# Attention output computed transposed, with the softmax denominator broadcast by a matmul, in place of a final transpose pass

## The chip, the cores and the metric

One Trainium2 chip, all 8 cores. Each core runs the same program on one batch element (SEQ 2048, D_MODEL 1024). The time is the device time of the slowest core, in microseconds (us).

## The reference

Four layers, each a mixer and a SwiGLU feed-forward, both with modulated RMS norms and a residual. Half of the mixer is causal forgetting attention with 8 heads of 64, the other half a depthwise convolution. The part that the change touches:

```
s = einsum('bqhd,bkhd->bhqk', q_blk, k) * scale        # scale = 64 ** -0.5
s = s + c_blk[..., None] - cum_k                       # cum = cumsum(log_sigmoid(f_logit + b_f))
s = where(k_pos <= q_pos, s, -inf)
p = softmax(s, axis=-1)
attn = einsum('bhqk,bkhd->bqhd', p, v)
...
return concatenate([attn, u], axis=-1) @ w_o           # u: convolution branch
```

## The kernel before

Activations are kept feature-major (features on the partitions, tokens along the free axis), so that each projection is a matmul with the weights stationary. A small tracker (`op`, `dma`) records for each buffer the last writer and the readers and puts semaphore waits ahead of an instruction; each engine executes its instructions in the order in which the program issues them. The stages of a layer are separated by barriers: input projection (L414), the chain for the cumulated forget logits (L457), attention (L467), convolution (L538), output projection (L583), feed-forward (L619).

Attention loops over 8 heads and, within each, over 4 query blocks of 512 (i = 0 to 3). A block has 4i + 4 key tiles of 128. For each key tile `s_tile` computes the transposed score (keys on the partitions, queries along the free axis) in one of two PSUM banks by two or three matmuls: L493 (64 rows of q and k), on the four diagonal tiles L497 (the causal mask, 128 columns), and L499 (6 rows that add the forget bias). Diagonal tiles have 512, 384, 256 and 128 query columns. ACT's L502 then takes the exponential into one of four bf16 buffers `ptb`. `pv_tile` comes one tile later in program order: for each 128 queries one matmul L510 with the probabilities stationary and the 65 columns of `va` (64 values and a column of ones, which gives the softmax denominator) moving, accumulated in PSUM banks 2 to 5. At the end of a block the vector engine takes the reciprocal of the denominator, one element per partition (L522), and scales the 64 columns by it into `otok`, tokens on the partitions (L523).

Since the output projection wants features on the partitions, a last pass (L527 to L536) transposes `otok` by 256 matmuls against the identity in all four layers (64 a layer), four to a PSUM bank, and evacuates each bank into `qT`, alternately by ACT (L318) and by the vector engine (L323). After the barrier the vector engine builds the diagonal matrices of the convolution (L541), and its matmuls (L549) follow.

Of the kernel before, what the change touches and what calls it, by code (L numbers as in the profile page):

```python
# [7 lines left out]
F32 = mybir.dt.float32  # L8
BF16 = mybir.dt.bfloat16
U8 = mybir.dt.uint8  # L10
AF = mybir.ActivationFunctionType
ALU = mybir.AluOpType
# [4 lines left out]
NH = 8  # L17
# [16 lines left out]
class Tracker:  # L34
# [61 lines left out]
    def op(self, eng, fn, r=(), w=(), mark=False):  # L96
        e = self.E[eng]
        need = self._deps(eng, r, w, False)
        ins = self._emit(e, need, fn)
        idx = e["n"]  # L100
        e["n"] += 1
        e["last"] = ins
        if e["am"] or mark:
            ins.then_inc(e["sem"], 1)
            e["marks"].append(idx)
        tok = ("e", eng, idx)
        for res in r:
            res.r[eng] = tok
        for res in w:
            res.w = tok  # L110
            res.r = {}
        return ins
# [44 lines left out]
def build(NL, dbg=False, stop=99):  # L157
# [20 lines left out]
    def at(name, shape, dt, off=None):  # L178
        nb = int(np.prod(shape[1:])) * (4 if dt == F32 else 2)
        if off is None:  # L180
            off = cur[0]
            cur[0] += (nb + 31) // 32 * 32
            assert cur[0] <= base + ARENA, (name, cur[0] - base)
        return nc.alloc_sbuf_tensor_at(name, list(shape), dt, offset=off)

    xT = at("xTs", [128, 8, T], F32)
    h_off = cur[0]
    hT = at("hT", [128, 8, T], BF16)
    r3_off = cur[0]
    qT = at("qT", [128, 4, T], BF16)  # L190
    k_off = cur[0]
    kT = at("kT", [128, 4, T], BF16)
    va = at("va", [128, 16, NH, 65], BF16)
# [9 lines left out]
    ident = at("ident", [128, 128], BF16)  # L203
    ones_b = at("ones_b", [128, 128], BF16)
# [8 lines left out]
    rec = at("rec", [128, 8], F32)  # L213
# [4 lines left out]
    hF32 = at("hF32", [128, 8, 1024], F32, off=h_off)  # L218
    diag = at("diag", [128, 4, CK, 128], BF16, off=h_off)
    ptb = [at("ptb%d" % i, [128, 512], BF16, off=h_off + i * 1024) for i in range(4)]  # L220
    otok = at("otok", [128, 16, 512], BF16, off=h_off + 4096)
    cumq = [at("cumq0", [6, T], BF16, off=h_off + 20480), at("cumq1", [6, T], BF16, off=sq_off)]
    cumk = [at("cumk0", [6, T], BF16, off=h_off + 24576), at("cumk1", [6, T], BF16, off=sq_off + 4096)]
    spl = at("spl", [8, 3 * T], BF16, off=h_off + 20480)
# [3 lines left out]
    ps = [nc.alloc_psum_tensor("ps%d" % i, [128, 512], F32) for i in range(8)]  # L228
    bank = [Res() for _ in range(8)]
# [3 lines left out]
    qres = [[Res() for _ in range(4)] for _ in range(4)]  # L233
    kres = [[Res() for _ in range(4)] for _ in range(4)]
    vres = [Res() for _ in range(16)]
# [5 lines left out]
    constres = Res()  # L241
# [2 lines left out]
    derresA = [Res(), Res()]  # L244
    ysres = [Res() for _ in range(8)]
    ptres = [Res() for _ in range(4)]
    otres = [Res() for _ in range(16)]
    cumres = [Res(), Res()]
    splres = Res()
    fres = Res()  # L250
# [4 lines left out]
    recres = Res()  # L255
    miscres = Res()

    op = tr.op
# [55 lines left out]
    def evac(out_ap, in_ap, r, w, scale=None):  # L314
        evac_rr[0] ^= 1
        if evac_rr[0]:
            if scale is None:
                op("act", lambda a: a.activation(out=out_ap, in_=in_ap, func=AF.Copy), r=r, w=w)  # L318
            else:
                op("act", lambda a: a.activation(out=out_ap, in_=in_ap, func=AF.Identity, scale=scale), r=r, w=w)  # L320
        else:
            if scale is None:
                op("dve", lambda v: v.tensor_copy(out=out_ap, in_=in_ap), r=r, w=w)  # L323
            else:
                op("dve", lambda v: v.tensor_scalar(out=out_ap, in0=in_ap, scalar1=scale, scalar2=None, op0=ALU.mult),
                   r=r, w=w)
# [140 lines left out]
    def attention():  # L467
        for b in range(2):
            extra = [splres] if b == 0 else ([fres] + sqres)
            op("dve", lambda v: v.memset(cumq[b][:], 1.0), w=[cumres[b]] + extra)  # L470
            op("dve", lambda v: v.memset(cumk[b][:], -1.0), w=[cumres[b]] + extra)
        cnt = 0
        for h in range(int(os.environ.get('ATT_H', NH))):
            fc = h // 2
            pr = (h % 2) * 64
            b = h % 2
            src = scr_d[h:h + 1, :].rearrange("o (r t) -> (o r) t", r=3)
            tr.dma("sp", out=cumq[b][0:3, :], in_=src, r=[scrres], w=[cumres[b]])
            tr.dma("sp", out=cumk[b][3:6, :], in_=src, r=[scrres], w=[cumres[b]])
            for i in range(int(os.environ.get('ATT_I', 4))):  # L480
                nj = 4 * i + 4
                tiles = []

                def s_tile(j):
                    nonlocal cnt
                    sb = cnt % 2
                    pb_ = cnt % 4
                    cnt += 1
                    c0 = max(0, j - 4 * i) * 128
                    qs = slice(i * 512 + c0, (i + 1) * 512)  # L490
                    ks = slice(j * 128, (j + 1) * 128)
                    diagonal = j >= 4 * i
                    op("pe", lambda p: p.matmul(ps[sb][:, c0:512], lhsT=kT[pr:pr + 64, fc, ks], rhs=qT[pr:pr + 64, fc, qs],  # L493
                                                start=True, stop=False),
                       r=[kres[fc][j // 4], qres[fc][i]], w=[bank[sb]])
                    if diagonal:
                        op("pe", lambda p: p.matmul(ps[sb][:, c0:c0 + 128], lhsT=ident[:], rhs=maskb[:], start=False, stop=False),  # L497
                           r=[constres], w=[bank[sb]])
                    op("pe", lambda p: p.matmul(ps[sb][:, c0:512], lhsT=cumk[b][0:6, ks], rhs=cumq[b][0:6, qs],  # L499
                                                start=False, stop=True),  # L500
                       r=[cumres[b]], w=[bank[sb]], mark=True)
                    op("act", lambda a: a.activation(out=ptb[pb_][:, c0:512], in_=ps[sb][:, c0:512], func=AF.Exp),  # L502
                       r=[bank[sb]], w=[ptres[pb_]])
                    return (j, c0, pb_)

                def pv_tile(tl):
                    j, c0, pb_ = tl
                    for qbl in range(c0 // 128, 4):
                        qb = 4 * i + qbl
                        op("pe", lambda p: p.matmul(ps[2 + qbl][:, 0:65], lhsT=ptb[pb_][:, qbl * 128:(qbl + 1) * 128],  # L510
                                                    rhs=va[:, j, h, :], start=(j == 0), stop=(j == qb)),
                           r=[ptres[pb_], vres[j]], w=[bank[2 + qbl]], mark=(j == qb))

                prev = s_tile(0)
                for j in range(1, nj):
                    curt = s_tile(j)
                    pv_tile(prev)
                    prev = curt
                pv_tile(prev)
                for qbl in range(4):  # L520
                    qb = 4 * i + qbl
                    op("dve", lambda v: v.reciprocal(out=rec[:, qbl:qbl + 1], in_=ps[2 + qbl][:, 64:65]), r=[bank[2 + qbl]], w=[recres])  # L522
                    op("dve", lambda v: v.tensor_scalar(out=otok[:, qb, h * 64:(h + 1) * 64], in0=ps[2 + qbl][:, 0:64],  # L523
                                                        scalar1=rec[:, qbl:qbl + 1], scalar2=None, op0=ALU.mult),
                       r=[bank[2 + qbl], recres], w=[otres[qb]])
        tcnt = 0
        for fc in range(int(os.environ.get('ATT_T', 4))):  # L527
            for i in range(4):
                hb = tcnt % 2
                tcnt += 1  # L530
                for qbl in range(4):
                    qb = 4 * i + qbl
                    op("pe", lambda p: p.matmul(ps[hb][:, qbl * 128:(qbl + 1) * 128], lhsT=otok[:, qb, fc * 128:(fc + 1) * 128],
                                                rhs=ident[:], start=True, stop=True),
                       r=[otres[qb], constres], w=[bank[hb]], mark=(qbl == 3))
                evac(qT[:, fc, i * 512:(i + 1) * 512], ps[hb][:], [bank[hb]], [qres[fc][i]])  # L536

    def conv(l):  # L538
        pb = l * NPAR
# [217 lines left out]
def run_layers(x, c, NL, weights, cores=None):  # L757
    B = x.shape[0]
    if cores is None:
        cores = list(range(B))  # L760
    if NL not in _NC_CACHE:
        _NC_CACHE[NL] = build(NL)
    nc = _NC_CACHE[NL]
    in_maps = []
    for b in cores:
        m = dict(weights)
        m["xT"] = np.ascontiguousarray(x[b].T)
        m["cT"] = np.ascontiguousarray(c[b].reshape(8, 128).T)
        in_maps.append(m)
    res = run_bass_kernel_spmd(nc, in_maps, core_ids=list(range(len(cores))))  # L770
    out = np.empty((len(cores), T, D), np.float32)
    for i in range(len(cores)):
        out[i] = res.results[i]["outT"].T
    return out
# [10 lines left out]
```

How the kernel before makes its waits and increments, by code:

```python
    def resolve(self, tok):  # L46
        if tok[0] == "d":
            return tok[1], tok[2]
        e = self.E[tok[1]]
        idx = tok[2]
        if e["am"]:
            return e["sem"], idx + 1
        marks = e["marks"]
        k = bisect.bisect_left(marks, idx)
        if k == len(marks):
            e["last"].then_inc(e["sem"], 1)
            marks.append(e["n"] - 1)
        return e["sem"], k + 1
# [25 lines left out]
    def _emit(self, e, need, fn):  # L84
        items = list(need.values())
        for sem, val in items[:-1]:
            e["h"].wait_ge(sem, val)
            self.nwait += 1
        ins = fn(e["h"])
        if items:
            ins._wait_ge(*items[-1])
        for sem, val in items:
            e["seen"][sem.num] = val
        return ins
# [41 lines left out]
    def barrier(self, engs=("pe", "act", "dve")):  # L136
        toks = {}
        for x in engs:
            if self.E[x]["n"] > 0:
                toks[x] = self.resolve(("e", x, self.E[x]["n"] - 1))
        for x in engs:
            e = self.E[x]
            for y, (sem, val) in toks.items():
                if y == x:
                    continue
                if e["seen"].get(sem.num, 0) < val:
                    e["h"].wait_ge(sem, val)
                    e["seen"][sem.num] = val
# [1 line left out]
    def wait_all_dma(self, q):  # L150
        e = self.E[q]
        for S in self.dsems["sp"] + self.dsems["pool"]:
            if S[1] > 0:
                e["h"].wait_ge(S[0], S[1])
```

## Time and profile before

| what | value |
|---|---|
| median of 2 runs | 6119.19 us (6044.15 to 6194.23) |
| profiled execution, its own time | 6092.7 us |
| its span, first to last instruction of the slowest core | 6091.4 us |
| TensorE busy | 5193.3 us (85%) |
| TensorE weight loads | 2113.0 us (35%) |
| ScalarE busy | 1843.4 us (30%) |
| VectorE busy | 1542.8 us (25%) |

The rows come from one profiled execution, read on its slowest core. PE is TensorE, PEld its weight loads, DVE VectorE, ACT ScalarE. A matmul's recorded duration reaches beyond the next one's start, since matmuls are pipelined; the distance between two starts is what one costs in a stream. A matmul's form reads rows*columns of the stationary operand, then partitions x moving columns. PEclk is the granted share of the 2.4 GHz clock. A line number is that of the code above.

### The profile page before, as it was taken

What the parts mean: (1) busy time and instruction counts of PE and PEld (TensorE: products, weight loads), DVE (VectorE), ACT (ScalarE), POOL (GpSimd) and SP (SyncE); (2) the same over time, 40 slices, a digit from 0 to 9 for tenths busy, and PEclk for the clock granted to TensorE, in tenths of its full rate; (3) what the DMA queues carried; (4) which work ended last, traced back from release to release, by engine and by line L of the source; (5) the groups of instructions that cost most, each with busy time, mean ns of one, the idle gap of its engine ahead of it and who ended that gap; (6) DMA issues with size and microseconds to landing.
All of it is one profiled execution on the core that took longest, in us unless ns stands there. A gap on an engine that the chain in (4) does not pass through costs nothing.

```text
span 6091.4 us, 57970 instructions; the slowest of 8 cores (6032.3 to 6091.4 us)
## 1 busy us (share of the span) xinstructions
PE 5193.3 (85%) x23686; PEld 2113.0 (35%) x24000; DVE 1542.8 (25%) x2856; ACT 1843.4 (30%) x3087; POOL 123.6 (2%) x240
## 2 busy tenths in 40 slices
PE   1979986889789989599978998769998899868997
PEld 0423332434333334244433333324443233323443
DVE  0221134222321122512132112341222211343212
ACT  2233334211413333411232333431232333342111
POOL 0000000000000000000000000000000000000000
PEclk9955587999895559699987556879999555778887
DMA  8100000553220000074321000037441000003333
GB/s 162 28 9 1 1 1 7 105 100 69 46 36 1 1 1 1 14 144 75 71 37 22 1 1 1 0 56 127 71 73 28 9 1 1 1 7 56 66 60 89
DMA packets 36282, 240.32 MB, mean 39 GB/s; under 512 B 4304, under 2 KB 4432, under 8 KB 12944
## 3 DMA queue, kind: packets, MB, share of 16 engines
q0 software_dynamic: 32976, 218.18, 20.3%
q1 hardware_dynamic: 3040, 18.42, 0.9%
q8 instruction: 188, 3.08, 0.2%
q14 instruction: 78, 0.64, 0.0%
HBM read 445.98 MB, written 8.78 MB: 75 GB/s over the span
## 4 chain that ended last, share of the span: by engine, by line
issue 66%; PE 26%; DVE 3%; DMA 3%; ACT 1%; POOL 1%; SPq 0%; POOLq 0%; ACTq 0%; DVEq 0%
PE ps L410 10%; PE ps L651 5%; PE ps L499 2%; PE ps L493 2%; PE ps L549 2%; PE ps L510 1%; POOL ring L124 1%; PE ps L598 1%; DVE tmp L395 1%; DVE xTs L398 1%; DMA ring<-wA 1%; DMA cTs<-cT 1%; PE ps L497 0%; PE ps L430 0%; ACT hT L382 0%
## 5 line engine op out<-in xcount | busy, mean ns | idle before, releaser
L410 PE MATMUL ps<-hT,ring 128*128 128x512 bf16 x7509 | 1714.3, 388 | 113.8 <-ACT hT L382 65.2
L410 PEld LDWEIGHTS ps<-hT,ring 128*128 128x128 bf16 x7680 | 763.0, 100 | 1050.9 <-issue 215.8
L502 ACT ACTIVATE ptb<-ps 128x512 bf16<-128x512 f32 (+3 forms) x1280 | 682.1, 533 | 1152.2 <-PE ps L499 1146.7
L499 PE MATMUL ps<-cumq,cumk 6*128 6x512 bf16 (+3 forms) x1280 | 691.2, 540 | 92.0 <-DMA cumk<-scr 92.0
L493 PE MATMUL ps<-qT,kT 64*128 64x512 bf16 (+3 forms) x1280 | 690.2, 539 | 11.9 <-ACT fT L455 11.9
L651 PE MATMUL ps<-hid,ring 128*128 128x512 bf16 x2757 | 632.9, 391 | 23.9 <-DMA ring<-wFO 20.6
L635 ACT ACTIVATE tmp<-ps 128x512 f32<-128x512 f32 x352 | 210.1, 597 | 1062.8 <-PE ps L410 1030.8
L636 DVE TENSOR_TENSOR hid<-ps,tmp 128x512 bf16<-128x512 f32 x352 | 243.1, 692 | 1030.2 <-PE ps L410 1009.6
L549 PE MATMUL ps<-uT,diag 128*128 128x512 bf16 x1940 | 437.6, 384 | 75.6 <-DVE diag L541 73.5
L510 PE MATMUL ps<-va,ptb 128*128 128x65 bf16 x4352 | 470.5, 242 | 26.6 <-ACT ptb L502 26.0
L522 DVE RECIPROCAL rec<-ps 128x1 f32<-128x1 f32 x512 | 86.2, 168 | 1488.1 <-PE ps L510 1482.9
L510 PEld LDWEIGHTS ps<-va,ptb 128*128 128x128 bf16 x4352 | 270.4, 119 | 468.6 <-issue 401.4
L651 PEld LDWEIGHTS ps<-hid,ring 128*128 128x128 bf16 x2816 | 281.7, 100 | 372.1 <-issue 93.9
L375 PE MATMUL ps<-sq,ones_b 128*128 128x512 bf16 x255 | 128.8, 558 | 242.2 <-ACT sq L368 241.8
L549 PEld LDWEIGHTS ps<-uT,diag 128*128 128x128 bf16 x1984 | 194.4, 98 | 315.9 <-DVE diag L541 72.9
L499 PEld LDWEIGHTS ps<-cumq,cumk 6*128 6x128 bf16 x1280 | 128.0, 100 | 487.3 <-issue 335.4
L598 PE MATMUL ps<-qT,ring 128*128 128x512 bf16 x500 | 147.7, 421 | 121.5 <-DVE ystage L603 87.2
L318 ACT ACTIVATE ys<-ps 128x512 f32<-128x512 f32 x64 | 38.1, 595 | 508.6 <-PE ps L651 508.6
L382 ACT ACTIVATE hT<-tmp,mod,der 128x512 bf16<-128x512 f32 x256 | 184.0, 801 | 25.2 <-DVE tmp L380 25.2
L380 DVE TENSOR_TENSOR tmp<-xTs,tmp 128x512 f32<-128x512 f32 x256 | 162.4, 687 | 109.2 <-ACT tmp L331 108.8
L323 DVE COPY hF<-ps 128x512 f32<-128x512 f32 x64 | 44.3, 691 | 574.2 <-PE ps L651 574.2
L493 PEld LDWEIGHTS ps<-qT,kT 64*128 64x128 bf16 x1280 | 127.8, 100 | 171.1 <-issue 69.7
(97 smaller groups left out, 2871.3 us busy)
## 6 DMA issues: line engine op xcount, KB each, us to landing
ring<-wFI POOLq DMA_DIRECT2D x88, 1024.0 KB, 8.0
ring<-wA POOLq DMA_DIRECT2D x48, 1024.0 KB, 9.9
ring<-wFO POOLq DMA_DIRECT2D x64, 704.0 KB, 6.3
ring<-wIN POOLq DMA_DIRECT2D x20, 1024.0 KB, 8.4
xTs<-xT SPq DMA_DIRECT2D x8, 1024.0 KB
ring<-wO POOLq DMA_DIRECT2D x8, 1024.0 KB, 8.1
outT<-xTs SPq DMA_DIRECT2D x8, 1024.0 KB
cumq<-scr SPq DMA_DIRECT2D x32, 12.0 KB
```

Of the source, the lines that this page charges most:

```text
L380: op("dve", lambda v: v.tensor_tensor(out=tt[:], in0=xT[:, kc, ts], in1=rstd_t[:], op=ALU.mult), r=[xres[kc][tb], rstdres], w=[ttr])
L382: op("act", lambda a: a.activation(out=hT[:, kc, ts], in_=tt[:], func=AF.Identity, bias=mod[:, sh_off + kc: sh_off + kc + 1], scale=der[:, ...
L410: op("pe", lambda p: p.matmul(ps[bk][:], lhsT=W[:, kc * 512 + col0: kc * 512 + col0 + 128], rhs=hT[:, kc, ts], start=(kc == 0), stop=(kc = ...
L493: op("pe", lambda p: p.matmul(ps[sb][:, c0:512], lhsT=kT[pr:pr + 64, fc, ks], rhs=qT[pr:pr + 64, fc, qs], start=True, stop=False), r=[kres ...
L499: op("pe", lambda p: p.matmul(ps[sb][:, c0:512], lhsT=cumk[b][0:6, ks], rhs=cumq[b][0:6, qs], start=False, stop=True), r=[cumres[b]], w=[b ...
L502: op("act", lambda a: a.activation(out=ptb[pb_][:, c0:512], in_=ps[sb][:, c0:512], func=AF.Exp), r=[bank[sb]], w=[ptres[pb_]])
L510: op("pe", lambda p: p.matmul(ps[2 + qbl][:, 0:65], lhsT=ptb[pb_][:, qbl * 128:(qbl + 1) * 128], rhs=va[:, j, h, :], start=(j == 0), stop= ...
L549: op("pe", lambda p: p.matmul(ps[fc][:], lhsT=diag[:, fc, k, :], rhs=uT[:, fc, tb * 512 + k: tb * 512 + k + 512], start=(k == 0), stop=(k ...
L598: op("pe", lambda p: p.matmul(ps[bk][:], lhsT=W[:, kc * 512 + c0: kc * 512 + c0 + 128], rhs=rhs, start=(kc == 0), stop=(kc == 7)), r=[Wr, ...
L635: op("act", lambda a: a.activation(out=tt[:], in_=ps[bg][:], func=AF.Silu), r=[bank[bg]], w=[ttr])
L636: op("dve", lambda v: v.tensor_tensor(out=hid[:, hc, tbl * 512:(tbl + 1) * 512], in0=ps[bu][:], in1=tt[:], op=ALU.mult), r=[bank[bu], ttr] ...
L651: op("pe", lambda p: p.matmul(ps[bk][:], lhsT=W[:, hc * 128:(hc + 1) * 128], rhs=hid[:, hc, tbl * 512:(tbl + 1) * 512], start=(hc == 0), s ...
```

## The change

The PV matmul is turned round: `va` (128 keys x 65) is stationary and the probabilities move, one matmul per key tile with 128 to 512 moving columns, accumulated in one bank. The result has 64 feature rows and, in row 64, the denominators of the block's 512 queries. The vector engine takes the reciprocal of that row and splits it in two bf16 rows (`rhi`, `rlo`), ACT copies the 64 feature rows to SBUF, and `fin` broadcasts the reciprocal over 64 partitions by two matmuls with one row of ones and multiplies into `qT`. `fin` is issued after the first key tile of the next block. `otok` and the transpose pass are gone. Banks 2 and 3 hold PV results, banks 4 and 5 the broadcast.

```diff
+        pending = [None]
...
+                ob = 2 + ocnt % 2
+                bb = 4 + ocnt % 2
+                ot = ocnt % 2
+                ocnt += 1
...
                 def pv_tile(tl):
                     j, c0, pb_ = tl
-                    for qbl in range(c0 // 128, 4):
-                        qb = 4 * i + qbl
-                        op("pe", lambda p: p.matmul(ps[2 + qbl][:, 0:65], lhsT=ptb[pb_][:, qbl * 128:(qbl + 1) * 128],
-                                                    rhs=va[:, j, h, :], start=(j == 0), stop=(j == qb)),
-                           r=[ptres[pb_], vres[j]], w=[bank[2 + qbl]], mark=(j == qb))
+                    op("pe", lambda p: p.matmul(ps[ob][0:65, c0:512], lhsT=va[:, j, h, :], rhs=ptb[pb_][:, c0:512],
+                                                start=(j == 0), stop=(j == nj - 1)),
+                       r=[ptres[pb_], vres[j]], w=[bank[ob]], mark=(j == nj - 1))
 
                 prev = s_tile(0)
+                if pending[0] is not None:
+                    pending[0]()
+                    pending[0] = None
                 for j in range(1, nj):
...
-                for qbl in range(4):
-                    qb = 4 * i + qbl
-                    op("dve", lambda v: v.reciprocal(out=rec[:, qbl:qbl + 1], in_=ps[2 + qbl][:, 64:65]), r=[bank[2 + qbl]], w=[recres])
-                    op("dve", lambda v: v.tensor_scalar(out=otok[:, qb, h * 64:(h + 1) * 64], in0=ps[2 + qbl][:, 0:64],
...
-        for fc in range(int(os.environ.get('ATT_T', 4))):
-            for i in range(4):
...
-                for qbl in range(4):
...
-                    op("pe", lambda p: p.matmul(ps[hb][:, qbl * 128:(qbl + 1) * 128], lhsT=otok[:, qb, fc * 128:(fc + 1) * 128],
-                                                rhs=ident[:], start=True, stop=True),
...
-                evac(qT[:, fc, i * 512:(i + 1) * 512], ps[hb][:], [bank[hb]], [qres[fc][i]])
+                op("dve", lambda v: v.reciprocal(out=rden[64:65, :], in_=ps[ob][64:65, :]), r=[bank[ob]], w=[rdres])
+                op("dve", lambda v: v.tensor_copy(out=rhi[64:65, :], in_=rden[64:65, :]), r=[rdres], w=[rhres])
+                op("dve", lambda v: v.tensor_tensor(out=rden[64:65, :], in0=rden[64:65, :], in1=rhi[64:65, :], op=ALU.subtract),
+                   r=[rdres, rhres], w=[rdres])
+                op("dve", lambda v: v.tensor_copy(out=rlo[64:65, :], in_=rden[64:65, :]), r=[rdres], w=[rlres])
+                op("act", lambda a: a.activation(out=otmp[ot][0:64, :], in_=ps[ob][0:64, :], func=AF.Copy), r=[bank[ob]], w=[otres[ot]])
+
+                def fin(ob=ob, bb=bb, ot=ot, fc=fc, pr=pr, i=i):
+                    op("pe", lambda p: p.matmul(ps[bb][0:64, :], lhsT=ones_b[64:65, 0:64], rhs=rhi[64:65, :], start=True, stop=False),
+                       r=[rhres, constres], w=[bank[bb]])
+                    op("pe", lambda p: p.matmul(ps[bb][0:64, :], lhsT=ones_b[64:65, 0:64], rhs=rlo[64:65, :], start=False, stop=True),
+                       r=[rlres, constres], w=[bank[bb]], mark=True)
+                    op("dve", lambda v: v.tensor_tensor(out=qT[pr:pr + 64, fc, i * 512:(i + 1) * 512], in0=otmp[ot][0:64, :],
+                                                        in1=ps[bb][0:64, :], op=ALU.mult),
+                       r=[otres[ot], bank[bb]], w=[qres[fc][i]])
+
+                pending[0] = fin
+        pending[0]()
```

## Rows read from the trace of the kernel before

**Rows 1.** The page: span, busy time by engine, granted clock in 40 slices

```profile
span 6091.4 us, 57970 instructions; the slowest of 8 cores (6032.3 to 6091.4 us)
...
PE 5193.3 (85%) x23686; PEld 2113.0 (35%) x24000; DVE 1542.8 (25%) x2856; ACT 1843.4 (30%) x3087; POOL 123.6 (2%) x240
...
PEclk9955587999895559699987556879999555778887
```

**Rows 2.** Windows: attention, transposes, diagonal build of layer 1; attention of layer 2

```profile
core 6: us, PE busy (x) PEld busy (x) DVE busy (x) ACT busy (x) POOL busy (x), PEclk, DMA share, GB/s
346.56:781.76 435.20, 428.13 (x1853) 144.68 (x1854) 58.13 (x254) 170.53 (x320) 0.00 (x0) 0.50 0.00 1
781.76:793.26 11.50, 8.99 (x65) 5.76 (x65) 6.21 (x13) 4.78 (x8) 0.00 (x0) 0.50 0.00 0
793.26:810.97 17.71, 0.00 (x0) 0.13 (x2) 17.15 (x5) 0.00 (x0) 0.00 (x0) 0.50 0.00 1
1821.10:2256.30 435.20, 427.83 (x1851) 144.56 (x1851) 58.70 (x253) 170.25 (x319) 0.00 (x0) 0.50 0.00 1
```

**Rows 3.** Timeline (start, us, engine, line), a full key tile

```profile
601.18 0.40 PE L510 MATMUL ps<-va,ptb 128*128 128x65 bf16 x4
...
601.52 0.60 PE L493 MATMUL ps<-qT,kT 64*128 64x512 bf16 x1
...
602.05 0.60 PE L499 MATMUL ps<-cumq,cumk 6*128 6x512 bf16 x1
...
602.59 0.40 PE L510 MATMUL ps<-va,ptb 128*128 128x65 bf16 x4
602.76 0.60 ACT L502 ACTIVATE ptb<-ps 128x512 bf16<-128x512 f32 x1 [0.81 <-PE ps L499]
```

**Rows 4.** Timeline, the last key tiles of a query block and the next block's start

```profile
647.50 0.29 PE L497 MATMUL ps<-maskb,ident 128*128 128x128 bf16 x1
...
647.72 0.50 PE L499 MATMUL ps<-cumq,cumk 6*128 6x384 bf16 x1
...
648.15 0.40 PE L510 MATMUL ps<-va,ptb 128*128 128x65 bf16 x4
...
648.49 0.17 DVE L522 RECIPROCAL rec<-ps 128x1 f32<-128x1 f32 x1 [13.29 <-PE ps L510]
648.70 0.28 DVE L523 TENSOR_SCALAR otok<-ps,rec 128x64 bf16<-128x64 f32 x1
...
650.29 0.29 PE L510 MATMUL ps<-va,ptb 128*128 128x65 bf16 x2
650.45 0.28 ACT L502 ACTIVATE ptb<-ps 128x128 bf16<-128x128 f32 x1 [0.55 <-PE ps L499]
...
650.78 0.24 PE L510 MATMUL ps<-va,ptb 128*128 128x65 bf16 x1 [0.21 <-ACT ptb L502]
...
650.95 0.60 PE L493 MATMUL ps<-qT,kT 64*128 64x512 bf16 x1
651.15 0.17 DVE L522 RECIPROCAL rec<-ps 128x1 f32<-128x1 f32 x1
```

**Rows 5.** Groups by line and form (busy us, mean ns): vector operations

```profile
L522 DVE RECIPROCAL rec<-ps 128x1 f32<-128x1 f32 x512 | 86.2, 168 | 1488.1 <-PE ps L510 1482.9 <-DVE otok L523 0.7
L523 DVE TENSOR_SCALAR otok<-ps,rec 128x64 bf16<-128x64 f32 x512 | 145.2, 284 | 18.8 <-DVE rec L522 0.9
L352 DVE TENSOR_TENSOR mod<-ps,par_s 128x48 f32<-128x48 f32 x4 | 0.8, 208 | 122.4 <-PE ps L345 122.4
L603 DVE COPY ystage<-ps 128x512 f32<-128x512 f32 x128 | 85.1, 688 | 111.9 <-PE ps L598 111.9
L555 DVE CAST sq<-ystage 128x512 bf16<-128x512 f32 x64 | 27.3, 427 | 343.0 <-ACT ystage L552 343.0
L398 DVE TENSOR_TENSOR xTs<-xTs,tmp 128x512 f32<-128x512 f32 x256 | 177.1, 692 | 8.8
L362 DVE TENSOR_SCALAR nbf<-par_s 128x1 f32<-128x1 f32 x4 | 0.6, 153 | 0.1
```

More of the change, by code:

```diff
@@ L220, in build @@
     ptb = [at("ptb%d" % i, [128, 512], BF16, off=h_off + i * 1024) for i in range(4)]
-    otok = at("otok", [128, 16, 512], BF16, off=h_off + 4096)
+    rden = at("rden", [128, 512], F32, off=h_off + 4096)
+    rhi = at("rhi", [128, 512], BF16, off=h_off + 6144)
+    rlo = at("rlo", [128, 512], BF16, off=h_off + 7168)
+    otmp = [at("otmp%d" % i, [128, 512], F32, off=h_off + 8192 + i * 2048) for i in range(2)]
     cumq = [at("cumq0", [6, T], BF16, off=h_off + 20480), at("cumq1", [6, T], BF16, off=sq_off)]
@@ L246, in build @@
     ptres = [Res() for _ in range(4)]
-    otres = [Res() for _ in range(16)]
+    otres = [Res() for _ in range(2)]
+    rdres = Res()
+    rhres = Res()
+    rlres = Res()
     cumres = [Res(), Res()]
@@ L472, in attention @@
         cnt = 0
-        for h in range(int(os.environ.get('ATT_H', NH))):
+        ocnt = 0
+        pending = [None]
+        for h in range(NH):
             fc = h // 2
@@ L479, in attention @@
             tr.dma("sp", out=cumk[b][3:6, :], in_=src, r=[scrres], w=[cumres[b]])
-            for i in range(int(os.environ.get('ATT_I', 4))):
+            for i in range(4):
                 nj = 4 * i + 4
-                tiles = []
+                ob = 2 + ocnt % 2
+                bb = 4 + ocnt % 2
+                ot = ocnt % 2
+                ocnt += 1
                 def s_tile(j):
@@ L519, in attention @@
                 pv_tile(prev)
-                for qbl in range(4):
-                    qb = 4 * i + qbl
-                    op("dve", lambda v: v.reciprocal(out=rec[:, qbl:qbl + 1], in_=ps[2 + qbl][:, 64:65]), r=[bank[2 + qbl]], w=[recres])
-                    op("dve", lambda v: v.tensor_scalar(out=otok[:, qb, h * 64:(h + 1) * 64], in0=ps[2 + qbl][:, 0:64],
-                                                        scalar1=rec[:, qbl:qbl + 1], scalar2=None, op0=ALU.mult),
-                       r=[bank[2 + qbl], recres], w=[otres[qb]])
@@ L526, in attention @@
-        tcnt = 0
-        for fc in range(int(os.environ.get('ATT_T', 4))):
-            for i in range(4):
-                hb = tcnt % 2
-                tcnt += 1
-                for qbl in range(4):
-                    qb = 4 * i + qbl
-                    op("pe", lambda p: p.matmul(ps[hb][:, qbl * 128:(qbl + 1) * 128], lhsT=otok[:, qb, fc * 128:(fc + 1) * 128],
-                                                rhs=ident[:], start=True, stop=True),
-                       r=[otres[qb], constres], w=[bank[hb]], mark=(qbl == 3))
-                evac(qT[:, fc, i * 512:(i + 1) * 512], ps[hb][:], [bank[hb]], [qres[fc][i]])
+                op("dve", lambda v: v.reciprocal(out=rden[64:65, :], in_=ps[ob][64:65, :]), r=[bank[ob]], w=[rdres])
```

## The prediction, made before the changed kernel was run

> **What bounds the kernel now.** I read the page first [rows 1]: of 6091.4 us TensorE (PE) is busy 5193.3, VectorE (DVE) 1542.8, ScalarE (ACT) 1843.4. The clock line holds four troughs of fives, each beginning where a layer's attention begins. The stretches of the first and second layer [rows 2] fix it: attention lasts 435.2 us, its TensorE is busy 428 us (98%), and the granted clock is 0.50 throughout, the lower level (1.2 GHz). The transposes behind it last 11.50 us, and then 17.71 us pass in which the vector engine builds the convolution's diagonal matrices. Attention is 4 x 435.2 = 1741 us, 29% of the span, and its end is set by TensorE alone.
>
> Next the timeline of the steady loop [rows 3]. One key tile of 512 queries is the score matmul L493, the bias matmul L499, and four PV matmuls L510: starts at 601.52, 602.05, 602.59, then again. So 0.54 + 0.54 + 0.33 = 1.407 us per tile. A 512-column matmul takes 512/1.2 GHz = 0.427 us of columns; the other 0.11 is lost at each change of operand shape (64, 6, 128 rows). Four PVs of 65 columns cost 4 x 0.054 + 0.11 = 0.33. The exponential (0.60 us) is done long before its PV.
>
> Then the end of a query block [rows 4]: the four vector pairs (reciprocal 0.17, scale 0.28) run beside the matmuls, and TensorE goes from the last PV (650.78) to the next block's score (650.95) without a stall.
>
> **The PV matmul.** 4352 matmuls of 65 columns become 1280, one for each key tile, of 512, 384, 256 or 128 columns. The array time is by moving columns, so fewer instructions are more time. Per full tile: 0.54 in place of 0.33, +0.204 us; 224 such tiles a layer: +45.7. For 384 columns, 0.43 (the bias-to-PV interval 647.72 to 648.15 for 384 columns) in place of about 0.28: +0.15 x 32 = +4.7. For 256 columns nothing: TensorE waits there anyway for the last exponential, from 650.29 to 650.78 [rows 4], and 0.21 us of columns fit. For 128 columns 0.22 in place of 0.17: +0.05 x 32 = +1.5. Sum 51.9 a layer, **+208 us** in four. The new weights are 65 wide and no row shows that load: if the 0.11 is their loading, it would halve (1.1 thousand tiles x 0.055, -60 us); if the new shape costs a second such gap, +120 us. I take 0.11, as it is the same here for 6-row, 64-row and 128-row weights.
>
> **The transposes go.** 256 matmuls and 64 evacuations. Today 11.50 us lie between the last PV and the first diagonal matrix [rows 2]. The last block's new tail stands in their place (below, 7.3 us), so only 4.2 x 4 = **-17 us**. The 17.3 us of diagonal building stay.
>
> **The new tail of each query block, 32 a layer.** Let T be the start of the last PV. A reader of the PV bank starts 0.34 us after a 65-column matmul (648.15 to 648.49 [rows 4]); with 128 columns, 0.39. Then a chain in which each waits for the one before, about 0.04 us apart: reciprocal of one partition x 512, copy to bf16, subtract, copy to bf16. Copy and subtract have rows [rows 5]: 0.43 and 0.69 us (the time goes by elements per partition, so one partition saves nothing). After it come two one-row matmuls, the second of which needs the last copy, and the multiply.
>
> The reciprocal of 512 elements is shown nowhere. [Rows 5] bound it. Reading PSUM, 48 elements take 208 ns and 512 take 688, so 1.04 ns each on 158 fixed: at that pace 0.69 us, the lower end. But the one-element reciprocal takes 168 ns, 10 more than 158, and 15 more than the fixed part of the shortest one-element row (153). If that is the price of an element, 512 cost 5.3 or 7.8 us. I take 7 ns an element, near the reciprocal's own row but on its cheap side, because the fixed parts of forms differ by 5 ns: 0.158 + 3.58 = 3.74 us.
>
> The Trainium skill, "VectorE: DVE Perf Modes", section "First, the fixed hardware budget", says that reciprocal is an iterative divide with a repeat count of 8. Eight steps of 1.04 ns would be an estimate of 4.4 us, and the sum below would be 6997; at the plain pace it would be 6520. The 10 ns of the row lean to the page's side.
>
> So the chain is T + 0.39 + 3.74 + 0.03 + 0.43 + 0.04 + 0.69 + 0.04 + 0.43 = T + 5.79, and the second broadcast matmul starts at T + 5.85. The tail is issued after the next block's tile 0, and TensorE takes matmuls in program order: behind the waiting broadcast stand score 1, PV 0 and all the rest, and ACT's exponentials wait for those scores. Score 1 starts at 5.85 + 0.54 = T + 6.39. Without the tail it would start at 0.22 + 0.54 + 0.54 = T + 1.29, or with a mask matmul in tile 0 (0.22 [rows 4], blocks i = 0) at T + 1.51. Price 5.10 us for 24 blocks a layer, 4.88 for 7: 156.6 us, **+626 us** in four layers. Of the 5.10 about 1 us is the two matmuls themselves and 4 are idleness. The layer's last tail has nothing behind it: T + 5.85 + 0.70 (from a 512-column matmul to its reader, 602.05 to 602.76) + 0.69 = 7.3 us, counted above.
>
> **What is hidden.** The ACT copy of the PV bank (about 0.60 us, 128 times) starts at T + 0.39 and ends at T + 1.0, ahead of the next exponential, which can't start before T + 1.45; uncovered it would be 77 us. The multiply runs beside the next scores. DVE loses 231 us of small pairs and gains 128 x 6 us, but is busy only 58 of 435 us now; what counts is the chain's length, not its load. Two PV banks and two broadcast banks suffice, as the tail is over within one tile of the next block.
>
> **Sum.** 208 - 17 + 626 = +817. On the profiled execution's 6092.7 us: **6910 us**, 13% slower. That execution lies inside the two runs (6044 to 6194, median 6119), so I leave the sum on it.
>
> **Rivals.** (A) *The reciprocal runs at the plain pace*, 0.69 us: each tail is 3.05 us shorter, 128 x 3.05 = 390, so 6520 us. For it: every other DVE row goes at about 1 ns an element. Against: the reciprocal's own 168 ns. (B) *Slower still*, 10 to 15 ns an element: 1.54 x 128 = +197, 7107 us, up to 7436. For it the 168 taken literally; against, that fixed parts vary. (C) *The clock rises, and it is faster.* Attention runs at 1.2 GHz although busy 98%; full-height PV matmuls of 512 columns replace short ones, and the convolution, made of such matmuls, is granted 2.4 GHz soon after it starts. At 2.4 GHz a full tile is 3 x 0.27 = 0.80 us (ACT's 0.60 fits), 180 us a layer; the diagonal tiles 61; tails with the cheap reciprocal 31 x 2.5 = 77: 318 against 435, and with 7 less behind it -124 x 4, so 5597 us. It decides if idleness between blocks stays near 1 us. Against: scores and biases of 64 and 6 rows stay as they are, the clock never rose in four attention stages, and with my chain 4 us of idleness stand at each of 128 block ends; in this trace TensorE starts every attention low after such waiting.
>
> The Trainium skill, "TensorE: Matmul & The Clock Gate", "Part 1: The HAM clock gate (the "warmup" mystery)", says that sustained matmul activity releases the throttle. Here 98% busy with a 0.50 clock disagrees with it as put [rows 2]; by that rule alone the denser loop of (C) would be the likeliest.
>
> (D) *The change does not do what it says*: the compensation by the transposes is larger or the stall smaller than the rows allow, and nothing measurable is left. The transposes hold 46 us in all, so there is little room.
>
> **How the numbers follow.** Forecast 0.76, A 0.12, B 0.07, C 0.03, D 0.02. The forecast's own spread is 6800 to 7000 (reciprocal 3.0 to 4.4 us, PV gap either way). The range 6600 to 7120 takes in B's nearer end and, on the other side, reciprocals down to 1.3 us, and leaves out A, C, D and the far end of B, under 2 in 10. About 2% is what a measurement tells from no change: faster 0.03 (C), same 0.02 (D), slower 0.95.
>
> **What would show it.** In the new profile: attention near 640 us a layer at clock 0.50; the full tile 1.61 us with PV starts 0.54 behind the bias; a RECIPROCAL of 1 x 512 near 3.7 us; TensorE idle about 4 us at each block end, ended by the vector engine's last copy (L-line of rlo), 128 times; DVE's diagonal build 7.3 us after the last PV. Wrong if the reciprocal's row reads about 0.7 us, if the clock reads 1.0 inside attention, or if the broadcast waits for nothing.

## The result, and the profile after

The changed kernel is slower: ratio of its time to that of the kernel before 1.134, 95% interval 1.1275 to 1.1405. Its profiled execution took 6883.6 us, that of before 6092.7. In each of the two, the cores of one die lost some 40 us outside attention (medians of the dies 6833 and 6878 after, 6038 and 6077 before), so the differences here and in the experiments are read stage by stage.

The page of the changed kernel: span, busy times, granted clock, and the lines of its costliest new groups (busy us, mean ns of one, idle time before them and what ended it).

```profile
span 6882.5 us, 51556 instructions; the slowest of 8 cores (6829.7 to 6882.5 us)
...
PE 5593.4 (81%) x20928; PEld 2018.6 (29%) x20928; DVE 2000.5 (29%) x2440; ACT 1900.5 (28%) x3183; POOL 123.6 (2%) x240
...
PEclk9955558779895555989988555688998655587998
...
L532 DVE RECIPROCAL rden<-ps 1x512 f32<-1x512 f32 x128 | 429.4, 3355 | 1763.1 <-PE ps L519 1763.1
...
L540 PE MATMUL ps<-rhi,ones_b 1*64 1x512 bf16 x128 | 80.4, 628 | 368.5 <-DVE rhi L533 368.5
```

Beside [rows 1] the four troughs of fives are longer and just as low. The two lines to read are the last: a reciprocal of one row takes 3.36 us, and TensorE sat idle 368.5 us waiting for the first broadcast's input, 2.9 us for each of 128. That line did not exist before.

The windows of the changed kernel, attention of the first layer and then the stretch up to the diagonal build; [rows 2] has the counterparts.

```profile
346.05:984.39 638.34, 530.86 (x1146) 126.70 (x1145) 172.44 (x156) 188.66 (x350) 0.00 (x0) 0.50 0.00 1
984.39:991.55 7.16, 1.83 (x4) 0.37 (x3) 5.55 (x5) 0.87 (x2) 0.00 (x0) 0.50 0.00 0
```

From here on attention is measured from the start of its first exponential to the start of its last: 433.9 us a layer before, 638.2 after. From the last exponential to the first diagonal matrix it was 11.8 us before and is 7.16 now. 4 x (204.3 - 4.7) = 798 us, the whole change: the rest of a layer has the same length in both.

One block's end in the timeline of the changed kernel; [rows 4] is the same place before.

```profile
607.33 0.53 PE L519 MATMUL ps<-ptb,va 128*65 128x384 bf16 x1
...
607.79 0.28 PE L504 MATMUL ps<-qT,kT 64*128 64x128 bf16 x1
...
608.44 0.81 PE L519 MATMUL ps<-ptb,va 128*65 128x256 bf16 x2
...
609.19 0.61 PE L504 MATMUL ps<-qT,kT 64*128 64x512 bf16 x1
609.35 0.59 ACT L537 ACTIVATE otmp<-ps 64x512 f32<-64x512 f32 x1 [0.47 <-PE ps L519]
609.36 3.35 DVE L532 RECIPROCAL rden<-ps 1x512 f32<-1x512 f32 x1 [10.54 <-PE ps L519]
...
609.73 0.60 PE L510 MATMUL ps<-cumq,cumk 6*128 6x512 bf16 x1
...
612.75 0.42 DVE L533 CAST rhi<-rden 1x512 bf16<-1x512 f32 x1
613.20 0.68 DVE L534 TENSOR_TENSOR rden<-rden,rhi 1x512 f32<-1x512 f32 x1
...
613.22 0.63 PE L540 MATMUL ps<-rhi,ones_b 1*64 1x512 bf16 x1 [2.89 <-DVE rhi L533]
613.92 0.42 DVE L536 CAST rlo<-rden 1x512 bf16<-1x512 f32 x1
...
614.40 0.63 PE L542 MATMUL ps<-rlo,ones_b 1*64 1x512 bf16 x1 [0.55 <-DVE rlo L536]
...
614.96 0.60 PE L504 MATMUL ps<-qT,kT 64*128 64x512 bf16 x1
```

Read it down the PE lines: the last PV was issued at about 608.94 (its weight load stands there), the next block's tile 0 follows at 609.19 and 609.73, and then nothing until 613.22. Score 1 starts at 614.96, 6.02 us after the last PV; in the kernel without a tail, below, it is 1.33 us (600.55 to 601.88 in its timeline).

### The profile page after: what moved, and what is told of

Its sections match the earlier page's. It is cut to its first block, busy times and chain, and to the rows that moved or that the text cites. A ratio compares the mean times of both kernels' runs of the same rounds, so it can differ in the third digit from the quotient of the medians.

```text
span 6882.5 us, 51556 instructions; the slowest of 8 cores (6829.7 to 6882.5 us)
## 1 busy us (share of the span) xinstructions
PE 5593.4 (81%) x20928; PEld 2018.6 (29%) x20928; DVE 2000.5 (29%) x2440; ACT 1900.5 (28%) x3183; POOL 123.6 (2%) x240
## 4 chain that ended last, share of the span: by engine, by line
issue 68%; PE 23%; DVE 5%; DMA 2%; ACT 1%; POOL 1%; SPq 0%; POOLq 0%; ACTq 0%; DVEq 0%
PE ps L416 8%; PE ps L664 4%; PE ps L519 2%; PE ps L510 2%; PE ps L504 2%; PE ps L562 2%; DVE rden L532 2%; POOL ring L124 1%; PE ps L611 1%; DVE tmp L401 1%; DVE xTs L404 1%; DMA ring<-wA 1%; DMA cTs<-cT 1%; PE ps L436 0%; PE ps L508 0%
## 5 line engine op out<-in xcount | busy, mean ns | idle before, releaser
L532 DVE RECIPROCAL rden<-ps 1x512 f32<-1x512 f32 x128 | 429.4, 3355 | 1763.1 <-PE ps L519 1763.1
L519 PE MATMUL ps<-ptb,va 128*65 128x512 bf16 (+3 forms) x1280 | 732.9, 573 | 9.5 <-ACT ptb L513 0.4
L540 PE MATMUL ps<-rhi,ones_b 1*64 1x512 bf16 x128 | 80.4, 628 | 368.5 <-DVE rhi L533 368.5
L519 PEld LDWEIGHTS ps<-ptb,va 128*65 128x65 bf16 x1280 | 169.2, 132 | 467.8 <-issue 404.8
```

What stands on the lines that cost most here:

```text
L519: op("pe", lambda p: p.matmul(ps[ob][0:65, c0:512], lhsT=va[:, j, h, :], rhs=ptb[pb_][:, c0:512], start=(j == 0), stop=(j == nj - 1)), r=[ ...
L532: op("dve", lambda v: v.reciprocal(out=rden[64:65, :], in_=ps[ob][64:65, :]), r=[bank[ob]], w=[rdres])
```

## The experiments

All kernels of a group ran on one chip with the kernel before beside them. The times given are the profiled execution's, and attention is the mean over the layers.

**The tail issued later.**

```diff
-                if pending[0] is not None:
-                    pending[0]()
-                    pending[0] = None
                 for j in range(1, nj):
                     curt = s_tile(j)
+                    if j == 3 and pending[0] is not None:
+                        pending[0]()
+                        pending[0] = None
```

> The changed kernel with one edit: the two broadcast matmuls and the multiply of a query block are issued after the fourth score tile of the next block, not after the first. Theory (the cost is a wait: TensorE stands behind the vector engine's chain): the chain of 5 us is over by then, TensorE pays only the two matmuls, about 1.1 us, in place of 4.7 us a block, so 124 x 3.6 = 446 us less than the changed kernel's profiled 6884: 6440 us; TensorE idle ahead of the broadcast under 0.3 us. Rival (the tail's cost is its matmuls and change of shapes, or the turned PV itself): within 100 us of 6884. Rival (the clock rises once the idleness is gone): attention at 2.4 GHz, under 6000 us.

Measured 6377 us, attention 522.8 us a layer: 115.4 less than the changed kernel, 461 us in four layers, where 446 were expected. The instructions are the same in kind and number; only their place in TensorE's order changed. The window of its first attention:

```profile
346.93:869.66 522.73, 521.01 (x1146) 124.45 (x1145) 172.50 (x156) 188.55 (x350) 0.00 (x0) 0.50 0.00 1
```

TensorE is busy 521 of 523 us, and the granted clock is 0.50 still. So the idleness came from the place of the broadcast matmuls in TensorE's order, and removing it did not bring the clock up: the rival that idleness keeps the clock low fell here.

**The chain without its division.**

```diff
-                op("dve", lambda v: v.reciprocal(out=rden[64:65, :], in_=ps[ob][64:65, :]), r=[bank[ob]], w=[rdres])
+                op("dve", lambda v: v.tensor_copy(out=rden[64:65, :], in_=ps[ob][64:65, :]), r=[bank[ob]], w=[rdres])
```

> The changed kernel with the reciprocal replaced by a plain copy of the same 1 x 512 row from PSUM: the division is left out, all waits stay. Theory (every ns of the chain is a ns of TensorE): the copy takes 0.69 us in place of 3.36, so 128 x 2.67 = 341 us less, 6543 us. Rival (the chain is hidden behind the next block's first tile, or ACT is what TensorE waits for): within 60 us of 6884.

Measured 6497 us. The line of the operation in its place, and the window of attention:

```profile
L532 DVE COPY rden<-ps x128: 689/689/690, 351.9 to 5672.2; 1x512 f32<-1x512 f32 x128
```

```profile
347.63:903.31 555.68, 530.87 (x1146) 126.30 (x1145) 89.88 (x156) 188.54 (x350) 0.00 (x0) 0.50 0.00 1
```

Attention fell by 82.7 us a layer, and 2.66 more behind it: 4 x 85.4 = 341 us, the number expected. 2.67 us of vector work a block came back as 2.67 us of TensorE (31 x 2.67 = 82.7). PE's busy time did not move (530.9 in both windows), all of it was idleness.

**The turned PV alone.** No reciprocal, splits, broadcast or multiply; the division by the denominator is left out.

```diff
-                op("dve", lambda v: v.reciprocal(out=rden[64:65, :], in_=ps[ob][64:65, :]), r=[bank[ob]], w=[rdres])
...
-                op("act", lambda a: a.activation(out=otmp[ot][0:64, :], in_=ps[ob][0:64, :], func=AF.Copy), r=[bank[ob]], w=[otres[ot]])
-
-                def fin(ob=ob, bb=bb, ot=ot, fc=fc, pr=pr, i=i):
...
-                pending[0] = fin
-        pending[0]()
+                op("act", lambda a: a.activation(out=qT[pr:pr + 64, fc, i * 512:(i + 1) * 512], in_=ps[ob][0:64, :], func=AF.Copy), r=[bank[ob]], w=[qres[fc][i]])
```

> The changed kernel without the tail: no reciprocal, splits, broadcast or multiply; ACT copies the unnormalised 64 rows straight into the output buffer. The division by the denominator is left out. It shows the turned PV alone. Theory: 6884 - 124 x 4.70 - 4 x 5.6 = 6279 us, which is the kernel before (6093) + about 57 x 4 for longer PV matmuls - about 41 for the transposes. Rival (turning PV is itself a gain that the tail eats): under 6093 us.

Measured 6243 us, attention 494.2 us a layer:

```profile
348.48:842.66 494.18, 491.94 (x1084) 118.63 (x1083) 0.18 (x1) 188.81 (x350) 0.00 (x0) 0.50 0.00 1
```

So the turned PV is no gain in itself: 494.2 - 433.9 = +60.3 us a layer, +241 in four. The three kernels split the attention's 204.3: 60.3 is PV, 522.8 - 494.2 = 28.6 the two broadcast matmuls (0.92 us in each of 31 blocks), and 638.2 - 522.8 = 115.4 the wait that the later tail avoids.

**The bias matmul with all 128 rows**, on the kernel with the late tail. The added rows are zero in both operands.

```diff
-    cumq = [at("cumq0", [6, T], BF16, off=h_off + 20480), at("cumq1", [6, T], BF16, off=sq_off)]
+    cumq = [at("cumq0", [128, T], BF16, off=h_off + 20480), at("cumq1", [128, T], BF16, off=sq_off)]
...
-            op("dve", lambda v: v.memset(cumq[b][:], 1.0), w=[cumres[b]] + extra)
+            op("dve", lambda v: v.memset(cumq[b][:], 0.0), w=[cumres[b]] + extra)
...
+            op("dve", lambda v: v.memset(cumq[b][0:6, :], 1.0), w=[cumres[b]])
...
-                    op("pe", lambda p: p.matmul(ps[sb][:, c0:512], lhsT=cumk[b][0:6, ks], rhs=cumq[b][0:6, qs],
+                    op("pe", lambda p: p.matmul(ps[sb][:, c0:512], lhsT=cumk[b][:, ks], rhs=cumq[b][:, qs],
```

> The edit of e1 (tail issued late), and the bias matmul with 128 rows in place of 6 (the added rows are zero in both operands), so that bias and PV have the same height, as have mask and bias. Theory (the 0.11 us between matmuls is a change of row count, not the work): bias to PV and mask to bias lose it, 1152 x 0.11 + 512 x 0.11 = 180 us less than e1, clock still 0.50: about 6260 us. Rival (the granted clock hangs on how much of the array's height the matmuls use): clock 1.0 in part of attention and well under 6000 us. Rival (the gap is weight loading): no change from e1.

Measured 6220 us, against 6260 expected; attention 479.0, 43.8 us a layer less than with the late tail alone, where 180 / 4 = 45 were expected. Its timeline, PE alone:

```profile
560.94 0.61 PE L512 MATMUL ps<-cumq,cumk 128*128 128x512 bf16 x1
561.34 0.63 PE L521 MATMUL ps<-ptb,va 128*65 128x512 bf16 x1
561.91 0.61 PE L506 MATMUL ps<-qT,kT 64*128 64x512 bf16 x1
562.45 0.29 PE L510 MATMUL ps<-maskb,ident 128*128 128x128 bf16 x1
562.53 0.63 PE L512 MATMUL ps<-cumq,cumk 128*128 128x512 bf16 x1
```

Bias to PV is 0.40 us now (0.54 before), mask to bias 0.08 (0.22), while PV to score, 128 to 64 rows, is 0.57 and score to mask 0.54 as ever. These rows lie in a stretch with the granted clock at 0.50. A matmul with twenty times the rows costs less between neighbours that have as many. The gap belongs to the change of row count and not to loading weights, of which there are as many. The 43.8 us of the whole stage are not the gap's alone: the granted clock rose here for the first time in short stretches (0.54 on the mean in the first attention, 0.53 over the four), and TensorE's idle time in the first attention went from 1.7 us to 15.9. These were not separated. Padding also has a price: one more fill of `cumq` and of `cumk` for each of the two buffers, 1.76 us each, stands ahead of attention. Outside attention this kernel is 18 us longer, so that 4 x 43.8 - 18 = 157 us are left, the difference of 6377 and 6220.

**Score and bias in one matmul.** If TensorE is the bound and its time goes by moving columns, fewer of them should help most. In the kernel before, PV not turned, the head's q and k rows are copied beside its six bias rows into a padded buffer, and one matmul replaces two. Even heads use 70 rows, odd heads 128.

```diff
+            op("dve", lambda v: v.tensor_copy(out=cumq[b][pr:pr + 64, :], in_=qT[pr:pr + 64, fc, :]), r=qres[fc], w=[augres[b]])
+            op("dve", lambda v: v.tensor_copy(out=cumk[b][pr:pr + 64, :], in_=kT[pr:pr + 64, fc, :]), r=kres[fc], w=[augres[b]])
...
-                    op("pe", lambda p: p.matmul(ps[sb][:, c0:512], lhsT=kT[pr:pr + 64, fc, ks], rhs=qT[pr:pr + 64, fc, qs],
-                                                start=True, stop=False),
...
+                    op("pe", lambda p: p.matmul(ps[sb][:, c0:512], lhsT=cumk[b][0:70 if b == 0 else 128, ks],
+                                                rhs=cumq[b][0:70 if b == 0 else 128, qs], start=True, stop=not diagonal),
...
-                    op("pe", lambda p: p.matmul(ps[sb][:, c0:512], lhsT=cumk[b][0:6, ks], rhs=cumq[b][0:6, qs],
-                                                start=False, stop=True),
```

> The kernel before (PV not turned, transposes kept) with one idea: the six bias rows are joined to the 64 rows of q and k in a padded buffer for each head, so that score and bias are one matmul of 70 or 128 rows. Theory (TensorE at 1.2 GHz is the bound, by columns and by a gap at each change of row count): a full tile falls from 0.54 + 0.54 + 0.33 to 0.43 + 0.22 = 0.65 us, which is beside ACT's 0.60, so attention falls from 434 to about 200 us a layer, 6093 - 4 x 230 = 5170 us. Rival (TensorE's time is not the bound of the old loop): within 3% of before. Rival (the wait of each PV for its exponential takes over, with one tile of distance): attention 250 us or more a layer, 5370 us.

Measured 5271 us, ratio to before 0.872 (0.869 to 0.876); attention 234.2 us a layer, between the two expectations. In the first attention PV matmuls still waited 27.0 us for their exponentials, 93 times, so the rival of the short distance holds in part.

**The same with four score banks and PV two tiles behind.**

```diff
-                    sb = cnt % 2
+                    sb = (0, 1, 6, 7)[cnt % 4]
-                prev = s_tile(0)
-                for j in range(1, nj):
-                    curt = s_tile(j)
-                    pv_tile(prev)
-                    prev = curt
-                pv_tile(prev)
+                tl = [s_tile(0), s_tile(1)]
...
+                for j in range(2, nj):
+                    tl.append(s_tile(j))
+                    pv_tile(tl[j - 2])
+                pv_tile(tl[nj - 2])
+                pv_tile(tl[nj - 1])
```

> As the joined kernel (f_lag1), with four PSUM banks for scores in place of two and PV two tiles behind its score in place of one. Theory: ACT becomes the bound, 224 x 0.60 + 32 x 1.15 = 171 us plus waits at block ends, about 185 us a layer, 6093 - 4 x 249 = 5100 us. Rival (the distance changes nothing, TensorE still the bound): as f_lag1.

Measured 5089 us, attention 188.9, against 5100 expected; the wait for exponentials in the first attention fell from 27.0 us to 2.5. Windows of single heads in it, the first two with 70 rows, the last two with 128:

```profile
402.00:427.00 25.00, 22.95 (x181) 13.66 (x180) 7.52 (x29) 19.66 (x38) 0.00 (x0) 0.58 0.01 2
449.50:475.50 26.00, 23.92 (x191) 14.41 (x188) 8.26 (x34) 20.37 (x40) 0.00 (x0) 0.59 0.01 2
428.00:449.00 21.00, 18.69 (x192) 9.11 (x190) 8.02 (x33) 17.94 (x40) 0.00 (x0) 0.95 0.01 3
476.00:496.50 20.50, 18.03 (x188) 8.84 (x187) 7.65 (x31) 17.58 (x39) 0.00 (x0) 0.95 0.01 2
```

The same work, about 190 matmuls, at 0.58 of the clock with 70 rows and at 0.95 with 128.

**128 rows in the even heads too.**

```diff
-                op("dve", lambda v: v.memset(cumq[b][64:128, :], 1.0), w=[cumres[b], augres[b]] + extra)
+                op("dve", lambda v: v.memset(cumq[b][64:128, :], 0.0), w=[cumres[b], augres[b]] + extra)
...
+                op("dve", lambda v: v.memset(cumq[b][64:70, :], 1.0), w=[cumres[b]])
...
-                    op("pe", lambda p: p.matmul(ps[sb][:, c0:512], lhsT=cumk[b][0:70 if b == 0 else 128, ks],
-                                                rhs=cumq[b][0:70 if b == 0 else 128, qs], start=True, stop=not diagonal),
+                    op("pe", lambda p: p.matmul(ps[sb][:, c0:512], lhsT=cumk[b][:, ks],
+                                                rhs=cumq[b][:, qs], start=True, stop=not diagonal),
```

> As f_old, but the joined score matmul has 128 rows in the even heads too (the added rows are zero in both operands); columns and number of matmuls are the same. In f_old the even heads (70 rows) ran at the lower clock and took 25.8 us, the odd ones (128 rows) at the upper clock and took 21.6 us. Theory (the granted clock follows the rows that the matmuls use, beside their columns): the even heads go to 1.0 too, 16 x 4.2 = 67 us less, 5085 - 67 = 5018 us. Rival (something else in the even heads, such as the buffer's place or the copies): clock and time as f_old.

Measured 5037 us against 5018 expected, ratio to before **0.832** (0.827 to 0.837), the fastest complete version of this study. The windows of the first attention, of the kernel with 70 rows and then of this one:

```profile
354.98:543.80 188.82, 173.03 (x1531) 95.59 (x1529) 64.56 (x262) 153.20 (x319) 0.00 (x0) 0.74 0.01 2
```

```profile
357.99:531.10 173.11, 151.62 (x1531) 74.73 (x1529) 64.50 (x262) 144.12 (x319) 0.00 (x0) 0.94 0.01 2
```

The same 1531 matmuls, 15.7 us less (16.3 on the mean of the layers), clock 0.94 in place of 0.74. With columns and number of matmuls unchanged, the zero rows alone brought the upper clock. They cost nothing inside attention, but filling them takes two more vector operations ahead of it, 2.25 us from start to start. Outside attention this kernel is 13 us longer, and 4 x 16.3 - 13 = 52 us is the difference of 5089 and 5037.

**The turned PV in this setting, with the tail early, after the fourth score, or late.** These kernels have the joined score, four score banks and PV two tiles behind; they differ from each other only in where the pending tail is issued: between `s_tile(0)` and `s_tile(1)` (early), at `j == 3`, or at `j == nj - 1` (late).

```diff
-                    if j == 3 and pending[0] is not None:
+                    if j == nj - 1 and pending[0] is not None:
                         pending[0]()
                         pending[0] = None
```

> The changed kernel with the tail issued after the next block's fourth score, and with score and bias joined, four score banks and PV two tiles behind. Theory: the turned PV no longer costs (0.43 a tile at 1.2 GHz, 0.22 at 2.4, under ACT's 0.60), but ACT has 32 copies more a layer (19 us) and the vector engine's chain, 5.6 us for each of 32 blocks = 179 us, is as long as ACT's stretch; the transposes' 11.8 us become 7. So attention about 205 us a layer, 5150 us, level with or 50 us above f_old. Rival (once the scores are joined, turning PV wins by the transposes): 30 us under f_old.

> As f_new, but the tail at the place of the change, right after the next block's first score. Theory: TensorE stands about 4.5 us at each block end again, and ACT, now the bound, stands with it, since at most two scores wait for it: f_new + 124 x 3.7 = 460 us more, about 5610 us. Rival (with ACT the bound TensorE's wait is hidden): within 60 us of f_new.

> As f_new, with the tail of a block issued after the last score of the next block, not after the fourth. In f_new a tile takes about 0.75 us, so four tiles no longer cover the chain of 5.2 us. Theory (f_new's excess over f_old is again TensorE's wait for the chain): only the short next blocks (i = 0, 7 a layer) still wait, about 2 us each, and the vector engine has 5.6 us a block, 179 us a layer, so attention falls from 340 to about 225 us a layer: 5677 - 4 x 115 = 5217 us. Rival (the tail costs by its matmuls and ACT copies): within 60 us of 5677.

Measured 5677 us with the tail after the fourth score (f_new), 5862 early, 5231 late; attention 340.6, 375.8 and 229.1. The unturned kernel in the same setting has 5089 and 188.9. Both of the first two expectations missed. I had put f_new at 5150, forgetting that with the joined score the next block's first four scores are out about 2 us after the last PV (in f_new's timeline that PV starts at 492.64, the fourth score at 494.34), while the chain still lasts 5.2: its tail was early again. For the same reason the early kernel lost only 4 x (375.8 - 340.6) = 141 us to it and not 460. The line of the first broadcast matmul in f_new and in the late kernel: what its engine's idle time waited for (us, times; weight loads and matmuls counted together, so that one wait can stand in it twice).

```profile
  DVE rhi L549: 633.7, 256
```

```profile
  DVE rhi L549: 182.0, 75
```

The late kernel came to 5231 where 5217 was expected. The vector engine is busy there 180 of 229 us a layer, of which 32 chains take 5.6 each:

```profile
351.51:580.17 228.66, 193.12 (x824) 72.03 (x823) 180.15 (x167) 160.95 (x351) 0.00 (x0) 0.83 0.01 1
```

**And without the tail** (the division is left out):

> As f_new without reciprocal, splits, broadcast and multiply (the division by the denominator is left out): the turned PV alone where ACT is the bound. Theory: the turned PV is then free, ACT has 171 us of exponentials and 19 us of copies a layer: about 200 us a layer and no transposes, 5677 - 4 x (140 + 6) = 5093 us. Rival (turned PV is dear here too): over 5300 us.

Measured 4990 us in the fastest execution, against 5093 expected; the trace, of another one, is read on core 0, whose span is 4981.7 us, attention 175.1 us. Its first attention, and in it the third head (70 rows) and the fourth (128):

```profile
350.26:527.21 176.95, 158.33 (x756) 58.98 (x762) 8.90 (x13) 160.46 (x350) 0.00 (x0) 0.95 0.01 2
...
396.00:418.00 22.00, 20.18 (x95) 7.75 (x96) 1.22 (x2) 19.49 (x44) 0.00 (x0) 0.92 0.01 2
418.50:440.00 21.50, 19.08 (x95) 7.00 (x96) 1.38 (x2) 20.03 (x44) 0.00 (x0) 1.00 0.00 2
```

Turned PV is no longer dear once the scores are joined: 175.1 us stand beside the 172.6 of the unturned kernel with 128 rows everywhere, at nearly the same clock (0.95 and 0.94), though 19 us of ACT copies a layer are in it. Like with like, 70 rows in the even heads of both, the unturned kernel has 188.9 at 0.74 (first layer), so there the turned PV is 13.8 us a layer faster. That is not a fair race to the end, since this kernel leaves the division out and the unturned ones have it. Here the even heads too ran mostly at the upper clock in spite of 70 rows (0.92 in the window above, 0.58 in that of the unturned kernel), so the row count of the score matmul alone does not decide it; the PV matmuls that stood between them had 128 rows and 512 columns. What remained dear was the tail: 229.1 - 175.1 = 54 us a layer at the best place tried. In the first attention 23.9 us of that are TensorE's waits for `rhi` and `rlo`; its busy time is 34.8 us longer, with the broadcast matmuls in it and the granted clock at 0.83 in place of 0.95, which were not separated.

## Why the prediction was right

The forecast was +817 us on the profiled execution; the stages give +798, and 6910 us stands beside 6884. The mechanism held term by term. That the sum came so close is in part luck: PV was 33 us too low, the tails 50 too high, and the two nearly cancel. Point by point:

- *TensorE at 1.2 GHz is the bound of attention.* Right. Its clock read 0.50 in all four attentions of the changed kernel, and the vector work taken out of the chain came back one to one (2.67 us a block).
- *The PV matmul, +208 us.* Measured alone, +241. The mis-sized term is the gap around the 65-column weights: bias to PV is 0.54 us as taken, but PV to the next score is 0.57, not 0.54, and 0.25 in place of 0.22 for the short tile. About 0.03 us for each of 320 tiles is 9.6 us, near the missing 60.3 - 51.9 = 8.4 us a layer. It lies inside the -60 to +120 that I had set for it.
- *The transposes, -17 us.* Measured 4 x (11.83 - 7.16) = -19. The transpose pass was never worth more than 46 us, so nothing that replaced it at 5 us a block could pay.
- *The tails, +626 us.* Measured 4 x (28.6 + 115.4) = +576. The step by step chain held: score 1 began 6.02 us after the last PV, 6.39 predicted. The difference is the reciprocal, 3.36 us and not 3.74. From one element's 168 ns I had made 7 ns an element; it is (3355 - 158)/512 = 6.2. The 7 ns stood on a difference of 10 ns between rows whose fixed parts differ by 5, with 10 and 15 ns an element as near; that it came within 12% is partly luck too.
- *The rule on the reciprocal* (the Trainium skill, "VectorE: DVE Perf Modes", "First, the fixed hardware budget": a repeat count of 8, from which I had made eight steps, 4.4 us by estimate) pointed the right way and too far: beyond the fixed 158 ns, 3355 ns is 6.0 steps of 1.04 ns an element.
- *Rival A*, the reciprocal at the plain pace, fell by that row. Its price was right, though: the experiment with the copy removed 341 us for 2.67 us a block, as its 390 for 3.05.
- *Rival B* fell by the same row.
- *Rival C*, the clock rises, did not happen. I had counted the idleness at block ends as one reason against; the late tail removed it (521 of 523 us busy) and the clock still read 0.50. The other reason, that scores and biases kept their 64 and 6 rows, fits the runs: without a tail, the turned kernel read 0.50 with these rows and 0.95 with joined scores of 70 and 128. Joining also takes matmuls away, so it doesn't single out the rows; the step from 70 to 128 rows in the even heads of the unturned kernel does (0.74 to 0.94 in the first attention, same matmuls). The rule that sustained activity brings the full clock (the Trainium skill, "TensorE: Matmul & The Clock Gate", "Part 1: The HAM clock gate (the "warmup" mystery)") is thus not enough as it is put: 98% and 99.7% busy stood at 0.50.

## What to carry to other kernels

The time of these vector operations went by the elements along the free axis (a copy of 1 x 512 took 0.69 us, as one of 128 x 512 did): moving a per-row factor from 128 partitions x 1 to 1 partition x 512 made a reciprocal of 0.17 us into one of 3.36, and a matmul that needs it, placed too early in TensorE's order, turned nearly all of it into idle time (2.67 us taken off the chain gave 2.67 us of TensorE back). Before replacing a pass, price it (46 us of 6093 here) and price what each block gets in its place. And when matmuls stay at the lower clock although the engine is full, look at the rows they use: joining score and bias took this kernel to 0.872 of its time, four score banks with PV two tiles behind took 5271 us to 5089, and padding with zeros to 128 rows 5089 to 5037, 0.832 in all, where turning PV had made it 1.134.

## What had not been expected of the hardware

- Zero rows are faster than no rows: at a granted clock of 0.50 the PV matmul starts 0.40 us after a bias matmul with 128 rows and 0.54 us after one with 6. An estimate of what a change of row count between neighbours costs at that clock is 0.11 to 0.14 us: 0.54 and 0.57 us from start to start against the 0.43 of 512 columns. Beside PV matmuls of 65 moving columns, heads with joined matmuls of 70 rows ran at 0.58 of the clock, of 128 rows at 0.95.
- Exponentials back to back cost less than their own duration. In the timeline of f_new three of them take 1.54 us together, and four 2.03, although one alone takes 0.60: about 0.48 us apart.

```profile
482.53 1.54 ACT L527 ACTIVATE ptb<-ps 128x512 bf16<-128x512 f32 x3
...
493.47 2.03 ACT L527 ACTIVATE ptb<-ps 128x512 bf16<-128x512 f32 x4
```

  My floor of 190 us a layer for ACT (171 of exponentials and 19 of copies) was therefore too high, and attention went under it, to 175.
- Left open: how the granted clock weighs rows against columns (heads of 70-row scores read 0.58 beside 65-column PVs and 0.92 beside 512-column ones), and what the gap at a change of row count consists of. No run here settles either.
